# Moving the homes of the matmul's moving operands relative to the weight ring in a Fourier and pooling encoder block

### Which function is being tuned?

```python
h = rmsnorm(x, norm1_g);  z = h @ w_in
za = z[..., :512].reshape(b, s, 4, 128);  zb = z[..., 512:].reshape(b, s, 4, 128)
ya = einsum('bshc,hcd->bshd', fftn(za, axes=(1, 3), norm='ortho').real, w_fourier)
yb = einsum('bsgc,gcd->bsgd', centred_mean(zb, (2, 4, 8, 16)) - zb, w_pool) * pool_scale
x = x + concatenate([ya, yb]) @ w_out
h = rmsnorm(x, norm2_g)
x = x + (silu(h @ w_gate) * (h @ w_up)) @ w_down
y = rmsnorm(x, normf_g)
```

### Which lines change?

xt, and what begins at the same place, is moved up to the next place that lies 1024 bytes past `start` modulo 2048; everything behind it in the buffer moves along. The spectra, rows of 1560 bytes before, get rows of 1664 bytes. Two tiles of squares, own_sq and own_sum, lie where the windows of the pooling come later.

```diff
+ROW = 2048
+SPEC_ROW = 416
...
         window_at = mixing_at + 4 * GROUPS * WIDE
+        own_sq, own_sum = (sb(f"own_{n}", [P, WIDE], at=window_at + 4 * WIDE * i) for i, n in enumerate(("sq", "sum")))
...
+        place[0] += (start + ROW // 2 - place[0]) % ROW
         front = place[0]
         xt_hi = sb("xt_hi", [P, KT, WIDE], F32R)
         xt_lo = sb("xt_lo", [P, KT, WIDE], F32R)
         ring = place[0]
         x_raw = [sb(f"x_raw{i}", [P, D]) for i in range(X_RAW - X_OVER_XT)]
-        own_sq, own_sum = (sb(f"own_{n}", [P, WIDE]) for n in ("sq", "sum"))
...
-        size = 4 * KT * 2 * SPEC
-        s_hi = sb("s_hi", [P, KT, 2, PASSES, ROWS], F32R, at=front)
-        s_lo = sb("s_lo", [P, KT, 2, PASSES, ROWS], F32R, at=front + size)
+        size = 4 * KT * SPEC_ROW
+        s_hi = sb("s_hi", [P, KT, SPEC_ROW], F32R, at=front)
+        s_lo = sb("s_lo", [P, KT, SPEC_ROW], F32R, at=front + size)
...
-                    act.activation(s_hi[:, f].rearrange("p a r t -> p (a r t)"), bank[f][:, 0:2 * SPEC], ACT.Copy,
+                    act.activation(s_hi[:, f, 0:2 * SPEC], bank[f][:, 0:2 * SPEC], ACT.Copy,
                                    scale=g1(f)).then_inc(s_hi_done, 1)
...
-                    tile(i, bank[h][:, 0:2 * SPEC], lambda k: s_hi[:, k, :, :, :].rearrange("p a r t -> p (a r t)"),
-                         lambda k: s_lo[:, k, :, :, :].rearrange("p a r t -> p (a r t)"), range(KT), True, True,
+                    tile(i, bank[h][:, 0:2 * SPEC], lambda k: s_hi[:, k, 0:2 * SPEC],
+                         lambda k: s_lo[:, k, 0:2 * SPEC], range(KT), True, True,
```

More of the change, by code:

```diff
@@ L715, in rest_of_spectrum @@
                     dve.wait_ge(s_hi_done, f + 1)
-                    dve.scalar_tensor_tensor(out=s_lo[:, f].rearrange("p a r t -> p (a r t)"), in0=bank[f][:, 0:2 * SPEC], scalar=g1(f),
-                                             in1=s_hi[:, f].rearrange("p a r t -> p (a r t)").bitcast(F32),
+                    dve.scalar_tensor_tensor(out=s_lo[:, f, 0:2 * SPEC], in0=bank[f][:, 0:2 * SPEC], scalar=g1(f),
+                                             in1=s_hi[:, f, 0:2 * SPEC].bitcast(F32),
                                              op0=ALU.mult, op1=ALU.subtract).then_inc(s_ready, 1)
```

### What did one profiled run look like?

The page is one execution under the profiler, slowest core; times in us unless marked ns, Lnnn a source line. Parts: engine busy times, 40 slices in busy tenths (PEclk is TensorE's granted clock), DMA queues, the critical chain, the costliest instruction groups (busy, mean ns, idle before and its releaser), DMA issues.

```text
span 423.4 us, 6109 instructions; the slowest of 8 cores (418.6 to 423.4 us)
## 1 busy us (share of the span) xinstructions
PE 412.9 (98%) x2466; PEld 407.1 (96%) x2466; DVE 224.9 (53%) x343; ACT 179.9 (42%) x269; POOL 94.1 (22%) x98
## 2 busy tenths in 40 slices
PE   7899999999999999999999999999999999999993
PEld 7789999999999999999999999999999999999992
DVE  2788976976696566453545354535453333233203
ACT  4689773854443344434343434343433233322401
POOL 0370796000396011001000100010000011100201
PEclk9999999999999999999999999999999999999997
DMA  7999999472255145435343434343434444442003
GB/s 179 316 326 319 326 325 327 136 198 52 79 172 150 50 137 163 147 102 145 104 140 109 145 105 137 112 147 103 130 99 131 111 127 138 127 110 74 2 0 149
DMA packets 19755, 62.97 MB, mean 149 GB/s; under 512 B 2320, under 2 KB 4496, under 8 KB 19600
## 3 DMA queue, kind: packets, MB, share of 16 engines
q1 hardware_dynamic: 19584, 62.58, 49.0%
q10 hardware_dynamic: 144, 0.01, 0.1%
HBM read 61.01 MB, written 1.57 MB: 148 GB/s over the span
## 4 chain that ended last, share of the span: by engine, by line
PE 93%; DMA 2%; DVE 2%; SPq 1%; ACT 1%; issue 0%; POOL 0%; POOLq 0%; ACTq 0%
PE bank L876 27%; PE bank L877 27%; PE bank L878 27%; PE bank L924 10%; DMA xt_raw<-in_xt 2%; DVE w_lo L726 0%; SPq L360 0%; PE bank L956 0%; PE bank L1039 0%; DVE w_lo L677 0%; DVE xt_lo L682 0%; DVE n_lo L828 0%; SPq L363 0%; PE bank L1028 0%; ACT w_hi L515 0%
## 5 line engine op out<-in xcount | busy, mean ns | idle before, releaser
L677 DVE TENSOR_TENSOR w_lo<-w_raw,w_hi 128x1024 fp32r<-128x1024 f32 (+1 forms) x81 | 99.6, 1232 | 133.7 <-ACT w_hi L515 133.7
L515 ACT ACTIVATE w_hi<-w_raw 128x1024 fp32r<-128x1024 f32 (+1 forms) x81 | 84.0, 1038 | 88.9 <-PE bank L878 88.0
L876 PE MATMUL bank<-n_hi,w_hi 128*128 128x384 f32 x352 | 119.3, 339 | 0.3 <-DVE n_lo L828 0.3
L877 PE MATMUL bank<-n_lo,w_hi 128*128 128x384 f32 x352 | 118.9, 338 | 0.0
L878 PE MATMUL bank<-n_hi,w_lo 128*128 128x384 f32 x352 | 118.9, 338 | 0.0
L876 PEld LDWEIGHTS bank<-n_hi,w_hi 128*128 128x128 f32 x352 | 66.0, 187 | 0.7 <-DVE n_lo L828 0.6
L877 PEld LDWEIGHTS bank<-n_lo,w_hi 128*128 128x128 f32 x352 | 66.0, 187 | 0.1
L878 PEld LDWEIGHTS bank<-n_hi,w_lo 128*128 128x128 f32 x352 | 66.0, 187 | 0.0
L876 PE MATMUL bank<-h_hi,w_hi 128*128 128x384 f32 x176 | 59.5, 338 | 0.0
L877 PE MATMUL bank<-h_lo,w_hi 128*128 128x384 f32 x176 | 59.5, 338 | 0.0
L878 PE MATMUL bank<-h_hi,w_lo 128*128 128x384 f32 x176 | 59.5, 338 | 0.0
(11 more groups left out here) (138 smaller groups left out, 473.6 us busy)
## 6 DMA issues: line engine op xcount, KB each, us to landing
x_raw<-in_x SPq DMA_DIRECT2D x24, 512.0 KB, 14.3
w_raw<-in_w_gate SPq DMA_DIRECT2D x22, 512.0 KB, 3.6
w_raw<-in_w_up SPq DMA_DIRECT2D x22, 512.0 KB, 3.8
w_raw<-in_w_down SPq DMA_DIRECT2D x16, 512.0 KB, 3.8
w_raw<-in_w_out SPq DMA_DIRECT2D x8, 512.0 KB, 5.3
w_raw<-in_w_down SPq DMA_DIRECT2D x8, 384.0 KB, 3.3
w_raw<-in_w_in SPq DMA_DIRECT2D x5, 512.0 KB, 15.2
w_raw<-in_w_in SPq DMA_DIRECT2D x6, 256.0 KB, 7.8
```

The lines of the kernel that those rows point to most:

```text
L515: act.activation(w_hi[i % SPLIT][:, 0:n], w_raw[i % RAW][:, 0:n], ACT.Copy).then_inc(w_hi_done, 1)
L677: dve.tensor_tensor(w_lo[i % SPLIT][:, 0:n], w_raw[i % RAW][:, 0:n], w_hi[i % SPLIT][:, 0:n].bitcast(F32), ALU.subtract).then_inc(w_ready, 1)
L876: pe.matmul(into, hi, m_hi, start=first, stop=False)
L877: pe.matmul(into, hi, m_lo, start=False, stop=False)
```

### How long did it take before?

| what | before |
|---|---|
| runs, us | 427.70, 426.02, 427.86 (median 427.7) |
| profiled execution: its own time / span of its slowest core | 425.24 / 423.4 us |
| spans of cores 0 to 7, us | 418.6, 423.4, 423.4, 423.4, 423.2, 420.6, 419.8, 423.4 |
| granted TensorE clock of the cores | 0.995 to 0.998 |
| TensorE matmul / weight load busy | 412.9 / 407.1 us |
| VectorE / ScalarE / GpSimd busy | 224.9 / 179.9 / 94.1 us |
| chain that ended last | TensorE 93%, DMA 2%, VectorE 2% |

### Faster or slower?

Change in run time: -1.0%.

With the change the kernel takes 422.17 us (median; 426.6 us before on the same chip); the ratio is 0.990, 95% interval [0.988, 0.992], so it is faster by 1.0%, about 4.4 us. The profiled execution took 423.38 us, the spans of its cores are 418.0 to 421.6 us.

The account below looks back on a forecast made before the run. The prediction took TensorE's pace from start to start to bound the kernel from 20 to 412 us. 1536 matmuls at 3.4 ns give 5.2 us, taken as 4.7: 427.7 - 4.7 = 423.0 us, range 419.0 to 428.6.

Parts of the forecast that it names:

- What bounds the kernel: From 20 us to 412 us, output projection and feed-forward: TensorE's pace from start to start bounds, nothing else is waited for.
- The size: Behind the second gate tile, 1536 matmuls save 3.4 ns each, 5.2 us; the forecast took 4.7 us.
- The place as the cause: Moving rows and simultaneous weight loads share the memory; distance modulo 512 from 192 to 0 might end 3.4 ns a matmul.
- third outcome: Both paces occur at one placement, so places decide nothing; time near 427.5 us; chance of within 0.5% was 0.33.
- The strongest way to the other side: Distance 0 makes both streams meet more often: another 3.4 ns on each of 1536 matmuls, 432.9 us; slower had 0.17.
- The spectra, 96 matmuls with longer rows: Only 96 matmuls of 390 columns, 338 to 357 ns long; a few ns on each is under 0.5 us.

### Why was the prediction right?

Forecast were 423.0 us and a gain of 4.7 us; 422.17 us and 4.4 us (ratio 0.990) were measured. The change moved the rows that stream through TensorE (the moving rows) from a distance of 192 to one of 0 bytes, modulo 512, from the ring of weight tiles. The main cause of the gain: while the feed-forward weights meet the moving rows of n and h, 1536 matmuls on each core go at 173.3 ns from start to start where the slow cores had 176.7 ns, 5.12 us in the measured chain of core 3 (271.36 to 266.24 us).

- What bounds the kernel: the prediction named TensorE's pace from start to start, and said that nothing else is waited for. The pace holds. One wait was passed over, 0.28 us for n_lo at the start of the feed-forward stage: short, but behind it six of eight cores were in a slower pace in the kernel before. No matmul was added or taken away, and the span of core 3 fell by 4.2 us, 5.12 us in that stage less 0.87 us that it came to it later.
- The size: 3.4 ns times 1536, 5.2 us, came from two paces in the trace of before, and measured is 5.12 us on core 3. The forecast then took 4.7 us with no row for the 0.5 us between; that 4.7 lies nearer to the measured 4.4 us than 5.2 does is luck. What the median lacks of the 5.12 us isn't traced further; in the profiled execution after, the slowest core came to this stage 2.61 us later than core 3, for a wait and a lower clock at its start. The cores that had 174.7 ns before had only 1.4 ns to give, and after it all eight are alike. The paces of 174.3 and 176.2 ns that the prediction worked out from the windows are 0.4 to 0.5 ns too low, since a window counts the matmuls over its edges too; the sum didn't rest on them.
- The place as the cause: with the place moved alone the ratio was 0.989 and all cores had 173.3 ns; with the rest of the change and not the place it was 1.000. With the place at 1216 bytes, a distance of 192 again, it was 0.999 and the slow paces were back. With the weight rings moved by the same 832 bytes, so that the rows lie where the change has them at the old distance, it was 1.002. So the distance decides, and 1024 bytes more change nothing. The prediction took the loss to lie in how the moving rows and the weight loads share the memory. That fits all of these runs, but isn't shown: no record shows a collision, and the rings are also written by DMA, ScalarE and VectorE, which moved with them.
- The doubt: both paces occurred at one placement, so a third outcome, in which the places decide nothing, was kept open. It didn't come, though both paces do occur at a distance of 192: there the fast pace lasts until a break in the stream and can be lost at it. In the kernel before all eight cores ran at 173.3 ns over y. Six had a slower pace behind the 0.28 us wait for n_lo (21 matmuls in 3.67 us on core 0), and all eight behind the matmul of ones for the norm. With that matmul replaced by a shorter one, six cores had 173.3 ns behind it and two 176.7 ns. At a distance of 0 or 256 no core held a slower pace in the profiles, though the same breaks came: on core 3 of the kernel after, three matmuls behind the wait took 0.55 us, and the next 21 took 3.64 us, 173.3 ns each. So what the distance decides is whether a slower pace, once entered, stays.
- The strongest way to the other side, a distance of 0 that makes the two streams meet more often and costs 432.9 us, didn't happen: at 0 the pace is 173.3 ns.
- The spectra, 96 matmuls with longer rows: under 0.5 us was said. The change without its move of the place had a ratio of 1.000 (interval 0.998 to 1.001).

The Trainium skill, "TensorE: Matmul & The Clock Gate", section "Step-by-step: what each phase is for", says that TensorE has two independent read ports, one for the moving operand and one for the weights. By that alone the two reads would not hinder each other. In the runs here the distance between the two operands in the partition costs or saves 1.4 to 3.4 ns a matmul, so their places matter all the same; what they share isn't shown. The same page, section "Wait — 56ns, not 53.3ns?", gives N / 2.4 GHz + 2.5 ns from start to start, an estimate of 162.5 ns for 384 columns; measured here, with a new weight load for each matmul, are 173.3 ns at best. What the other 10.8 ns are wasn't tried.

Left open: what it is that the rows and the rings share; why the slow pace has two levels, 174.7 and 176.7 ns, and which of the two a core takes; and what other distances than 0, 192 and 256 do.

### What carries over to other kernels?

Where TensorE is busy without a gap, read the distance from start to start, not the durations, in several stages and on all cores: two paces for the same shape are time to be had. Then look at the distance modulo 512 between the rows that stream and the weight tiles that load beside them. It is the same for every matmul here because the rows are 1536 bytes long and the weight tiles 512. Padding of 832 bytes in each partition gave 1%; two tiles had to share the place of others to make room for it. Try the move of the place by itself, and look at the pace of all cores and not only at the time: the time is that of the slowest core, and a kernel in which six cores of eight had the fast pace took 435.22 us against 436.39 us.

### What did the runs show of the hardware?

TensorE's pace can stay the same for hundreds of microseconds: at a distance of 192 bytes (modulo 512) between moving rows and weight rings each core stayed at one of 173.3, 174.7 or 176.7 ns, at a window clock of 1.00, until something broke the stream: a wait of 0.28 us, another kind of matmul, or a stretch at a lower clock. The last of these is seen here. With the weight rings moved by 832 bytes too, which restores the distance of 192, core 2 had 176.7 ns before its stretches at lower clock, as these windows show:

```profile
209.00:250.00 41.00, 41.00 (x234) 1.00 0.41 128
300.00:340.00 40.00, 40.00 (x228) 1.00 0.37 110
345.00:350.00 5.00, 5.00 (x28) 0.81 0.36 112
...
360.00:365.00 5.00, 5.00 (x27) 0.82 0.48 123
...
395.00:409.00 14.00, 14.00 (x78) 0.91 0.10 28
```

and behind the last of them its timeline has 21 matmuls in 3.64 us, 173.3 ns:

```profile
404.16 0.34 PE L878 MATMUL bank<-h_hi,w_hi 128*128 128x384 f32 x1
...
407.80 0.34 PE L878 MATMUL bank<-h_hi,w_hi 128*128 128x384 f32 x1
```

So at such a placement the time also depends on which pace each core happens to take: before the change the spans of the cores of one execution lay 4.8 us apart (418.6 to 423.4), five of them within 0.2 us of the top.
